# A two-layer encoder trunk: 96 token slots per expert instead of 128, a layer's first transposes by halves, and the last gathers in another order

## The chip, the cores and the metric

The kernel runs on one core of a Trainium2 chip. The metric is the device time of one execution in microseconds. Before the change it was 1234.43 us in the median of three runs (1230.85 to 1236.85). Engines are named as in the profile: PE is TensorE's matmul, PEld its load of the stationary operand, DVE VectorE, ACT ScalarE, POOL GpSimd, SP the engine that issues the loads of weights.

## What is computed

512 tokens of 1024 features pass two layers. Each adds an attention branch (layer 0 neighbourhood attention, layer 1 differential attention) and then a mixture of 16 experts, of which each token takes two:

```python
hid = jax.nn.silu(xb @ w_gate[e]) * (xb @ w_up[e])     # 1024 -> 512, twice
return hid @ w_down[e]                                 # 512 -> 1024
...
y = jnp.zeros_like(xt).at[slot_tok].add(ys * slot_w[:, None].astype(ys.dtype))
```

The router picks one group of four experts for a token and two experts in it, so 1024 (token, expert) pairs fall on 16 experts, 64 on the average, and how many fall on one is known only at run time. The arithmetic is float32; the kernel splits every operand into a rounded high part and the rest, and makes a product of three fp32r matmuls (high by high, high by low, low by high).

## The kernel before, in words

**Trunk.** The 512 tokens are four tiles (TT = 4) of 128 rows, `x[:, t, :]`. A layer begins with the product of x (1024 features, two halves b of four blocks of 128) and the QKV weights, in six column chunks of 512. For chunk 0 PE first transposes x, eight 128x128 blocks per tile (`transpose_h`, L1824; a half is four blocks and fills one PSUM bank), ACT copies a bank rounded (`turned`, L922), DVE subtracts that from the bank for the low part (`hT_low`, L1314), and then `project_half` (L1852) runs 12 matmuls of 512 columns per tile and half into bank 4 + t.

**Experts.** Every expert owns 128 slots, one per partition. DVE marks which token has which slot (`hits`, L1637), PE turns that into a list of token rows per slot (L2161) and gate weights (L2169). POOL gathers the rows of expert e by an indirect DMA into `xg` (L814; the first one at L817), PE transposes them (`transpose_x`, L2179, eight blocks), ACT and DVE make high (L1209) and low (L1646) of them. The transposed tokens are the stationary operand, 128 features by 128 slots; the weights stream past as 512 columns. An expert is 24 matmuls for gate and 24 for up (`up`, L2195), four transposes of the hidden rows (L2203) and 24 matmuls for down (`down`, L2220), each a separate group. ACT rounds each 1 MB half of the weights (L1160), DVE subtracts (L1548), and SP refills the ring as PE ends with a half. PE's order is written out: gate(e), up(e), transpose_x(e + 1), down(e - 1), transpose_hid(e).

**Putting back.** ACT scales the result (L1188) and writes 128 rows of 4 KB into `y_rows` (L1191), for experts 0 to 13. When the last of these is written, POOL adds rows of `y_rows` into x by eight indirect DMAs that accumulate (L828), one for each tile and choice: the first choices of tiles 0 to 2, the second choices of tiles 0 and 1, the first choice of tile 3, the second choices of tiles 2 and 3. A second choice of a tile waits until the first choice of that tile has landed (`rows_added[t]`). Tokens whose choice is expert 14 or 15 read a row of zeros instead. The results of experts 14 and 15 don't pass through memory: PE adds them by a product with a matrix of picks (L2300) into eight banks, two for each tile (`SUM_BANK`), and DVE adds these sums to a tile when both its gathers have landed (`last_add`, L1782, which raises `x_done`). Layer 1 then starts with the transposes of x; its first products wait for `x_done` too, since they go to banks 4 to 7, which hold the sums of tiles 2 and 3.

**If an expert has more tokens than slots.** A counter of the fullest expert goes to each engine; above 128 (`fullest(...) > P`) a branch runs further blocks of 128 slots for every expert. Evaluated on its inputs, the reference's router gives its fullest expert 79 tokens in layer 0 and 84 in layer 1. Experts 14 and 15 together get 145 of the 1024 pairs in layer 0 and 128 in layer 1.

## Time and profile before

| what | value |
|---|---|
| median of the runs | 1234.43 us |
| profiled execution, device time | 1234.09 us |
| its span | 1231.9 us |
| PE busy | 1154.6 us, 94% of the span |
| PEld busy | 927.8 us, 75% |
| DVE busy | 842.1 us, 68% |
| ACT busy | 765.3 us, 62% |
| POOL busy | 259.2 us, 21% |
| share of the chain that ended last: PE | 84% |
| share of that chain: DMA | 6% |

The device time of the profiled execution is 2.2 us longer than its span, which is what lies around the traced instructions. "Busy" counts an engine's own instructions; the chain that ended last says which of them the end waited for. PE runs at a granted clock, which the profile shows per stretch: 1.00 is 2.4 GHz, 0.50 is 1.2 GHz.

### The profile page before, as it was taken

The numbers are of one execution on the slowest core, as the hardware profiler recorded it, in microseconds if no ns is written. First come the engines' busy times: TensorE is split into PE (matmuls) and PEld (weight loads), VectorE is DVE, ScalarE is ACT, GpSimd is POOL, SyncE is SP. The second block draws the span as 40 slices with busy tenths as digits, with TensorE's granted clock in tenths as the row PEclk, the third lists the DMA queues.
The fourth block names the chain that finished last, engine by engine and source line by source line (L and its number), as shares of the span: only waits on it lengthen the run. The fifth ranks groups of instructions, "written<-read, shape, count | busy, mean of one in ns | idle before, by whom it ended". The sixth has DMA issues, their size and how long they took to land.

```text
span 1231.9 us, 17215 instructions
## 1 busy us (share of the span) xinstructions
PE 1154.6 (94%) x5900; PEld 927.8 (75%) x5900; DVE 842.1 (68%) x1065; ACT 765.3 (62%) x1013; POOL 259.2 (21%) x248
## 2 busy tenths in 40 slices
PE   6999999896999999999899998998969999999995
PEld 5788766585788888888788885666858888888884
DVE  3533176546799888988633325887377999888982
ACT  5534376616397887788444535786255877887771
POOL 1604465002021001100500071321021111101113
PEclk9999999897899999999999999999979999999998
DMA  9642233075699999998943230100837999999969
GB/s 296 183 152 81 85 105 90 9 272 201 211 374 395 398 394 381 396 378 315 201 156 135 93 143 16 46 30 8 329 152 276 379 385 398 395 395 376 394 230 203
DMA packets 130886, 291.23 MB, mean 236 GB/s; under 512 B 14488, under 2 KB 20776, under 8 KB 130832
## 3 DMA queue, kind: packets, MB, share of 16 engines
q1 hardware_dynamic: 113552, 253.07, 56.8%
q0 software_dynamic: 7072, 17.34, 6.1%
q10 hardware_dynamic: 10208, 20.11, 4.2%
q8 instruction: 33, 0.54, 0.2%
q14 instruction: 21, 0.17, 0.0%
HBM read 277.35 MB, written 21.52 MB: 243 GB/s over the span
## 4 chain that ended last, share of the span: by engine, by line
PE 84%; DMA 6%; DVE 4%; ACT 3%; issue 2%; POOL 1%; SPq 0%; ACTq 0%; POOLq 0%; DVEq 0%
PE psum L1852 29%; PE psum L2195 27%; PE psum L2220 12%; DMA x<-y_rows,slot_of 3%; PE psum L2179 2%; PE psum L2048 2%; PE psum L1984 2%; PE psum L1889 1%; PE psum L1956 1%; PE psum L2064 1%; PE psum L1968 1%; PE psum L2055 1%; PE psum L1824 1%; PE psum L2203 1%; DMA y_rows<-work 1%
## 5 line engine op out<-in xcount | busy, mean ns | idle before, releaser
L2195 PE MATMUL psum<-ring_rounded,work_rounded 128*128 128x512 f32 x480 | 188.3, 392 | 0.0
L1852 PE MATMUL psum<-ring_rounded,hT_rounded 128*128 128x512 f32 x448 | 171.4, 395 | 4.5 <-DVE h_rounded L1314 4.5
L1852 PE MATMUL psum<-work_rounded,hT_rounded 128*128 128x512 f32 x448 | 175.6, 392 | 0.0
L1852 PE MATMUL psum<-work_rounded,h_rounded 128*128 128x512 f32 x416 | 162.4, 390 | 0.0
L2220 PE MATMUL psum<-down_hi_rounded,work_rounded 128*128 128x512 f32 x480 | 156.0, 395 | 0.0
L1548 DVE TENSOR_TENSOR ring_rounded<-ring,down_hi_rounded 128x2048 fp32r<-128x2048 f32 x60 | 134.8, 2287 | 28.7 <-ACT down_hi_rounded L1160 28.7
L1548 DVE TENSOR_TENSOR ring_rounded<-ring,hT_rounded 128x2048 fp32r<-128x2048 f32 x64 | 143.8, 2283 | 0.0
L1548 DVE TENSOR_TENSOR ring_rounded<-ring,h_rounded 128x2048 fp32r<-128x2048 f32 x64 | 143.6, 2282 | 0.0
L1160 ACT ACTIVATE h_rounded<-ring 128x2048 fp32r<-128x2048 f32 x64 | 119.4, 1918 | 10.1 <-PE psum L2195 5.7
L1299 DVE SCALAR_TENSOR_TENSOR ring_rounded<-ring,small,work_rounded 128x512 fp32r<-128x512 f32 x88 | 61.7, 764 | 87.6 <-ACT work_rounded L903 87.6
L1160 ACT ACTIVATE hT_rounded<-ring 128x2048 fp32r<-128x2048 f32 x64 | 118.9, 1905 | 0.0
L811 POOL COPY tok_one<-tok_row 128x1 int32 x30 | 31.1, 1037 | 405.6 <-PE psum L2179 405.6
L1160 ACT ACTIVATE down_hi_rounded<-ring 128x2048 fp32r<-128x2048 f32 x60 | 111.3, 1907 | 0.0
L2195 PEld LDWEIGHTS psum<-ring_rounded,work_rounded 128*128 128x128 f32 x480 | 91.1, 190 | 18.1
L2220 PEld LDWEIGHTS psum<-down_hi_rounded,work_rounded 128*128 128x128 f32 x480 | 90.2, 188 | 17.8
L1852 PEld LDWEIGHTS psum<-ring_rounded,hT_rounded 128*128 128x128 f32 x448 | 85.2, 191 | 22.2 <-DVE h_rounded L1314 4.8
L2220 PE MATMUL psum<-ring_rounded,work_rounded 128*128 128x512 f32 x256 | 99.8, 390 | 0.0
L1852 PEld LDWEIGHTS psum<-work_rounded,hT_rounded 128*128 128x128 f32 x448 | 84.4, 188 | 19.3 <-issue 1.9
L903 ACT ACTIVATE work_rounded<-ring,small 128x512 fp32r<-128x512 f32 x88 | 56.3, 714 | 64.9 <-issue 59.8
L2195 PE MATMUL psum<-h_rounded,work_rounded 128*128 128x512 f32 x240 | 93.6, 390 | 0.0
L2195 PE MATMUL psum<-h_rounded,xT_low_rounded 128*128 128x512 f32 x240 | 93.5, 390 | 0.0
L1852 PEld LDWEIGHTS psum<-work_rounded,h_rounded 128*128 128x128 f32 x416 | 78.2, 188 | 16.3
(227 smaller groups left out, 2168.8 us busy)
## 6 DMA issues: line engine op xcount, KB each, us to landing
ring<-in_moe_w_gate SPq DMA_DIRECT2D x64, 1024.0 KB, 10.7
ring<-in_moe_w_up SPq DMA_DIRECT2D x64, 1024.0 KB, 12.4
ring<-in_moe_w_down SPq DMA_DIRECT2D x64, 1024.0 KB, 12.7
y_rows<-work ACTq DMA_DIRECT2D x28, 512.0 KB, 6.8
ring<-in_na_w_qkv SPq DMA_DIRECT2D x12, 1024.0 KB, 9.5
ring<-in_diff_w_qkv SPq DMA_DIRECT2D x12, 1024.0 KB, 7.4
ring<-in_na_w_o SPq DMA_DIRECT2D x4, 1024.0 KB, 6.2
h_rows<-h ACTq DMA_DIRECT2D x8, 512.0 KB, 4.9
```

The source lines that it names most:

```text
L811: pool.tensor_copy(tok_one[:], tok_row[:, bass.ds(e, 1)]).then_inc(pool_step, 1)
L903: act.activation(rounded(w_hi_of(layer, c, b)[:, at]), half_chunk(layer, s, b)[:, at], ACT.Copy, scale=gain_col[:, layer, 4 * b + k:4 * b ...
L1160: act.activation(rounded(hi_unit(kind, b, e)), raw_unit(layer, odd, kind, b), ACT.Copy).then_inc(unit_hi, 1)
L1299: dve.scalar_tensor_tensor(rounded(raw), raw, gain_col[:, layer, 4 * b + k:4 * b + k + 1], read_rounded(w_hi_of(layer, c, b)[:, at]), ALU. ...
L1548: dve.tensor_tensor(rounded(raw), raw, read_rounded(hi_unit(kind, b, e)), ALU.subtract).then_inc(unit_split, 1)
L1824: ins = pe.transpose(psum[:, to, k * P:(k + 1) * P], x[:, t, at:at + P], ident)
L1852: ins = pe.matmul(bank(b0 + t), rounded(l), rounded(r[:, k, :]), start=b == 0 and k == 0 and n == 0, stop=b == 1 and k == 3 and n == 2)
L1984: ins = pe.matmul(psum[n * HD:(n + 1) * HD, 7, tiles[0] * P:tiles[0] * P + w], na_v[:, m, k, n * HD:(n + 1) * HD], na_pT[:, n, at:at + w], ...
L2048: pe.matmul(bank((4, 2)[t % 2] + c), qk[at:at + HD, 0, t * P:(t + 1) * P], qk[at:at + HD, 1, :], start=True, stop=True).then_inc(scores_fu ...
L2179: ins = pe.transpose(psum[:, 4 + b, k * P:(k + 1) * P], xg[:, at:at + P], ident)
L2195: ins = pe.matmul(bank(to), rounded(l[:, k, :]), rounded(r), start=k == 0 and n == 0, stop=k == KD - 1 and n == 2)
L2220: ins = pe.matmul(bank(to + n), rounded(l[:, k, :]), rounded(r), start=k == 0 and m == 0, stop=k == KF - 1 and m == 2)
```

## The change

- **96 slots.** `SLOTS = 96` replaces 128 wherever slots are counted. The stationary operand of all matmuls of the experts has 96 columns instead of 128 and their results 96 partitions; the streamed operand still has 512 columns. The transposes of gathered rows and of hidden rows stream 96 columns instead of 128. Copies of transposed tokens (ACT, DVE) have 384 columns instead of 512, a gather fetches 96 rows, a write of `y_rows` is 384 KB instead of 512 KB. The overflow branch is taken above 96, and then runs four further blocks of 128 instead of three.
- **x turned by halves.** In the first chunk of each layer the transposes go half by half: the first halves of tiles 0 and 1, then products and transposes in turn. A half needs one bank, so ACT's `turned` and DVE's `hT_low` take a half too. The explicit wait of the first products on `x_done` (3, 3, 4, 4) is gone.
- **Other banks for the last sums.** `SUM_BANK` is (0, 4, 2, 6): tile 1's sums lie in banks 4 and 5, where the first products of tiles 0 and 1 go.
- **Last gathers by choice.** All four first choices, then all four second choices.
- **Empty rows skipped.** The gathers' bound is one row lower, so that rows of experts 14 and 15 are out of bounds and are skipped.

```diff
@@ -40,10 +40,11 @@
 FAR = 1e30
 NO_TOKEN = SEQ
 BLOCKS = SEQ // P
-MORE = BLOCKS - 1
+SLOTS = 96
+MORE = -(-(SEQ - SLOTS) // P)
 FAR_ROW = 1 << 20
 GATHERED = NE - 2
...
@@ -324,31 +326,33 @@
-        hits = [hits_all[:, a] for a in range(2)]
+        hits = [hits_all[:, a, :, 0:SLOTS] for a in range(2)]
-        SUM_BANK = (0, 2, 4, 6)
+        SUM_BANK = (0, 4, 2, 6)
@@ -412,6 +416,10 @@
 
         def bank(b, w=CH):
             return psum[:, b, 0:w]
+
+        def slots(b, w=CH):
+
+            return psum[0:SLOTS, b, 0:w]
 
 
...
@@ -808,28 +816,30 @@
 
-                pool.indirect_dma_start(xg, None, h_rows, bass.IndirectOffsetOnAxis(ap=tok_row[:, 0:1], axis=0),
+                pool.indirect_dma_start(xg[0:SLOTS], None, h_rows,
+                                        bass.IndirectOffsetOnAxis(ap=tok_row[0:SLOTS, 0:1], axis=0),
                                         bounds_check=SEQ - 1, oob_is_err=False).then_inc(xg_loaded, 16)
                 with pool.Fori(0, NE - 1) as i, seen.turns(i, NE - 1, {pool_step: 1}):
                     gather(i + 1)
 
                 pool.wait_ge(slots_ready, layer + 1)
                 pool.wait_ge(y_written, 16 * GATHERED * (layer + 1) + 16)
-                for a, tiles in ((0, (0, 1, 2)), (1, (0, 1)), (0, (3,)), (1, (2, 3))):
-                    for t in tiles:
+                for a in range(2):
+                    for t in range(TT):
                         if a:
                             pool.wait_ge(rows_added[t], 32 * layer + 16)
                         pool.indirect_dma_start(x[:, t, :], None, y_rows,
                                                 bass.IndirectOffsetOnAxis(ap=slot_of[:, a * TT + t:a * TT + t + 1], axis=0),
-                                                bounds_check=ZERO_ROW, compute_op=ALU.add).then_inc(rows_added[t], 16)
-
-                with pool.If(fullest(pool, layer) > P):
+                                                bounds_check=ZERO_ROW - 1, oob_is_err=False, compute_op=ALU.add).then_inc(rows_added[t], 16)
+
...
@@ -1178,36 +1195,36 @@
-                    act.dma_start(y_rows[bass.ds(e * P, P)], y_sb).then_inc(y_written, 16)
+                    act.dma_start(y_rows[bass.ds(e * SLOTS, SLOTS)], y_sb[0:SLOTS]).then_inc(y_written, 16)
...
@@ -1634,26 +1652,26 @@
                 for a in range(2):
-                    dve.tensor_tensor(hits[a], iota.unsqueeze(1).to_broadcast([P, TT, P]), bc(rank_of[:, a], P),
+                    dve.tensor_tensor(hits[a], iota[:, 0:SLOTS].unsqueeze(1).to_broadcast([P, TT, SLOTS]), bc(rank_of[:, a], SLOTS),
...
@@ -1782,14 +1800,19 @@
                     dve.tensor_tensor(x[:, t, :].rearrange("p (n c) -> p n c", n=2), psum[:, SUM_BANK[t]:SUM_BANK[t] + 2, :],
                                       x[:, t, :].rearrange("p (n c) -> p n c", n=2), ALU.add).then_inc(x_done, 1)
 
-                for t in range(TT - 1):
-                    last_add(t)
+                last_add(0)
+                last_add(1)
                 if layer == 0:
-                    hT_low(1, 0)
-                last_add(TT - 1)
+                    hT_low(1, 0, 0)
+                    hT_low(1, 1, 0)
+                last_add(2)
                 if layer == 0:
-                    for t in range(1, TT):
-                        hT_low(1, t)
+                    hT_low(1, 2, 0)
+                last_add(3)
+                if layer == 0:
+                    hT_low(1, 3, 0)
+                    for t in range(TT):
+                        hT_low(1, t, 1)
 
 
         @block.tensor
...
@@ -1816,8 +1839,8 @@
                     pe.wait_ge(x_mixed, TT * (n - 1) + t + 1)
-                for b in range(2):
-                    to = 2 * (t % 2) + b
+                for b in halves:
+                    to = 2 * (t % 2) + b if n % 2 else 2 * b + t % 2
...
@@ -1907,19 +1930,29 @@
             for layer in range(2):
 
 
-                ahead = 2
-                for t in range(ahead):
-                    transpose_h(2 * layer, t)
-                for t in range(TT):
-                    for b in range(2):
-                        wait_read(2 * (t % 2) + b)
-                    if layer:
-                        pe.wait_ge(x_done, (3, 3, 4, 4)[t])
-                    project_half(layer, 0, 0, 0, t, TT)
-                    if t + ahead < TT:
-                        transpose_h(2 * layer, t + ahead)
-                for t in range(TT):
-                    project_half(layer, 0, 0, 1, t, TT)
+                def turn(t, b):
+                    transpose_h(2 * layer, t, halves=(b,))
+
+                def first_products(t, b):
+                    wait_read(2 * b + t % 2)
+                    project_half(layer, 0, 0, b, t, TT)
+
+                turn(0, 0)
+                turn(1, 0)
+                first_products(0, 0)
+                turn(2, 0)
+                first_products(1, 0)
+                turn(3, 0)
+                first_products(2, 0)
+                turn(0, 1)
+                first_products(3, 0)
+                turn(1, 1)
+                first_products(0, 1)
+                turn(2, 1)
+                first_products(1, 1)
+                turn(3, 1)
+                first_products(2, 1)
+                first_products(3, 1)
...
@@ -2158,7 +2191,7 @@
-                        ins = pe.matmul(bank(6, NE), hits[a][:, t, :], tok_hot[a][:, t, :],
+                        ins = pe.matmul(slots(6, NE), hits[a][:, t, :], tok_hot[a][:, t, :],
                                         start=a == 0 and t == 0, stop=a == 1 and t == TT - 1)
...
@@ -2176,7 +2209,7 @@
-                            ins = pe.transpose(psum[:, 4 + b, k * P:(k + 1) * P], xg[:, at:at + P], ident)
+                            ins = pe.transpose(psum[:, 4 + b, k * SLOTS:(k + 1) * SLOTS], xg[0:SLOTS, at:at + P], ident[0:SLOTS, 0:SLOTS])
                         ins.then_inc(x_turned, 1)
...
@@ -2192,7 +2225,7 @@
-                            ins = pe.matmul(bank(to), rounded(l[:, k, :]), rounded(r),
+                            ins = pe.matmul(slots(to), rounded(l[:, k, :]), rounded(r),
                                             start=k == 0 and n == 0, stop=k == KD - 1 and n == 2)
...
@@ -2200,7 +2233,7 @@
                     for k in range(KF):
-                        ins = pe.transpose(psum[:, 1, k * P:(k + 1) * P], hid[:, k * P:(k + 1) * P], ident)
+                        ins = pe.transpose(psum[:, 1, k * SLOTS:(k + 1) * SLOTS], hid[0:SLOTS, k * P:(k + 1) * P], ident[0:SLOTS, 0:SLOTS])
...
```

Three places of the programs' order, each before and after. First TensorE at the end of layer 0's experts and the start of layer 1: the last row of `add_up`, the transposes of x (`psum<-cst,x`) and the first products; the rows between repeat two matmuls on the high part (`hT_rounded`) and one on the low (`h_rounded`).

```order
L2300 MATMUL psum<-down_hi_rounded,first_hi_rounded 128x512 x32
L1824 MATMUL psum<-cst,x 128x128 x16
L1852 MATMUL psum<-ring_rounded,hT_rounded 128x512 x2
L1852 MATMUL psum<-ring_rounded,h_rounded 128x512
...
L1824 MATMUL psum<-cst,x 128x128 x8
L1852 MATMUL psum<-ring_rounded,hT_rounded 128x512 x2
...
L1824 MATMUL psum<-cst,x 128x128 x8
```

And the same place in the changed program:

```order
L2333 MATMUL psum<-down_hi_rounded,first_hi_rounded 128x512 x32
L1847 MATMUL psum<-cst,x 128x128 x8
L1875 MATMUL psum<-ring_rounded,hT_rounded 128x512 x2
L1875 MATMUL psum<-ring_rounded,h_rounded 128x512
...
L1847 MATMUL psum<-cst,x 128x128 x4
L1875 MATMUL psum<-ring_rounded,hT_rounded 128x512 x2
...
L1847 MATMUL psum<-cst,x 128x128 x4
```

The first products now come behind eight transposes instead of 16, and four instead of eight stand between further groups of 12 matmuls; there are six such groups of four instead of two of eight.

Second VectorE at the same place, its last adds (`x<-psum,x`) and the low parts of transposed x (`h_rounded<-psum,hT_rounded`), before:

```order
L1736 UNCONDITIONAL_BRANCH
L1782 TENSOR_TENSOR x<-psum,x 128x1024 x3
L1314 TENSOR_TENSOR h_rounded<-psum,hT_rounded 128x512 x2
L1782 TENSOR_TENSOR x<-psum,x 128x1024
L1314 TENSOR_TENSOR h_rounded<-psum,hT_rounded 128x512 x6
```

After:

```order
L1754 UNCONDITIONAL_BRANCH
L1800 TENSOR_TENSOR x<-psum,x 128x1024 x2
L1330 TENSOR_TENSOR h_rounded<-psum,hT_rounded 128x512 x2
L1800 TENSOR_TENSOR x<-psum,x 128x1024
L1330 TENSOR_TENSOR h_rounded<-psum,hT_rounded 128x512
L1800 TENSOR_TENSOR x<-psum,x 128x1024
L1330 TENSOR_TENSOR h_rounded<-psum,hT_rounded 128x512 x5
```

The low parts of the first halves of tiles 0 and 1 moved ahead of the third last add, which in the row before stood in front of every low part.

Third TensorE at the start of an expert stage (lists of tokens, gate weights, transposes of the first gathered rows, first gate products), before:

```order
L2161 MATMUL psum<-tok_hot,hits 128x16 x8
L2169 MATMUL psum<-small,hits 128x16 x8
L2179 MATMUL psum<-cst,work 128x128 x8
L2195 MATMUL psum<-first_hi_rounded,work_rounded 128x512
L2195 MATMUL psum<-ring_rounded,work_rounded 128x512
L2195 MATMUL psum<-first_hi_rounded,xT_low_rounded 128x512
```

After:

```order
L2194 MATMUL psum<-tok_hot,hits 96x16 x8
L2202 MATMUL psum<-small,hits 96x16 x8
L2212 MATMUL psum<-cst,work 128x96 x8
L2228 MATMUL psum<-first_hi_rounded,work_rounded 96x512
L2228 MATMUL psum<-ring_rounded,work_rounded 96x512
L2228 MATMUL psum<-first_hi_rounded,xT_low_rounded 96x512
```

The number of instructions is the same; the result of a transpose is 128x96, that of a product 96x512, and the matmuls for lists and gates have 96 rows of results.

## Rows read from the trace of the kernel before

**Rows 1.** Page: the chain that ended last, by line, share of the span
```profile
PE psum L1852 29%; PE psum L2195 27%; PE psum L2220 12%; DMA x<-y_rows,slot_of 3%; PE psum L2179 2%; PE psum L2048 2%; PE psum L1984 2%; PE psum L1889 1%; PE psum L1956 1%; PE psum L2064 1%; PE psum L1968 1%; PE psum L2055 1%; PE psum L1824 1%; PE psum L2203 1%; DMA y_rows<-work 1%
```

**Rows 2.** Chain of waits, one expert of the MoE loop: start, length, engine and line, instructions
```profile
435.48 10.92 PE psum L2195 x48
446.39 0.87 PE psum L2179 x8
447.27 5.46 PE psum L2220 x24
```

**Rows 3.** Windows: length, busy PE, PEld, DVE, ACT, POOL (instructions), PE clock, DMA share, GB/s
```profile
386.40:404.90 18.50, 18.50 (x89) 15.43 (x88) 16.59 (x11) 15.06 (x13) 1.98 (x2) 1.00 1.04 398
534.00:552.50 18.50, 18.50 (x89) 15.36 (x88) 16.58 (x12) 14.24 (x12) 1.96 (x2) 1.00 1.04 380
612.90:618.80 5.90, 5.90 (x16) 4.63 (x17) 2.42 (x3) 0.00 (x0) 0.00 (x0) 0.50 0.65 184
```

**Rows 4.** DMA issues, 386-405 and 536-555 us: KB each, median us from issue to landing
```profile
ring<-in_moe_w_gate SPq DMA_DIRECT2D x2, 1024.0 KB, 10.4
...
ring<-in_moe_w_gate SPq DMA_DIRECT2D x2, 1024.0 KB, 17.3
```

**Rows 5.** PE timeline, start of layer 1: start, busy, line, shapes, count, [idle before, releaser]
```profile
606.40 1.91 PE L1824 MATMUL psum<-cst,x 128*128 128x128 f32 x16
612.86 1.19 PE L1852 MATMUL psum<-ring_rounded,hT_rounded 128*128 128x512 f32 x2 [4.54 <-DVE h_rounded L1314]
```

**Rows 6.** Chain of waits, from the MoE of layer 0 to layer 1's first products
```profile
601.40 8.84 DMA x<-y_rows,slot_of
...
610.34 1.22 DVE x L1782
611.56 1.21 DVE h_rounded L1314 x2
...
612.86 5.46 PE psum L1852 x12
...
619.51 2.73 PE psum L1852 x12
```

**Rows 7.** DMA queue of the gathers, last 36 us: packets, MB, share of 16 engines
```profile
q0 software_dynamic: 1152, 4.19, 66.1%
```

**Rows 8.** Timeline of PE, first products of layer 0 MoE
```profile
316.24 0.63 PE L2195 MATMUL psum<-first_hi_rounded,xT_low_rounded 128*128 128x512 f32 x1
316.67 0.63 PE L2195 MATMUL psum<-first_hi_rounded,work_rounded 128*128 128x512 f32 x1
```

**Rows 9.** Timeline of PE, attention of layer 1, change of form
```profile
762.37 1.13 PE L2048 MATMUL psum<-work 64*128 64x512 f32 x4
763.43 0.66 PE L2055 MATMUL psum<-cst,h 128*128 128x128 f32 x4
```

**Rows 10.** Loads of the stationary operand by line: ns minimum/median/maximum, columns in the form
```profile
L1874 PEld LDWEIGHTS psum<-hT,wr x128: 105/110/111, 287.4 to 903.7; 128*32 128x32 f32 x128
...
L2195 PEld LDWEIGHTS psum<-ring_rounded,work_rounded x480: 187/188/333, 315.4 to 1197.8; 128*128 128x128 f32 x160
```

**Rows 11.** Chain of waits, attention of layer 0, eight head pairs' products
```profile
162.28 2.31 PE psum L1984 x24
```

**Rows 12.** The same line's matmuls by form
```profile
L1984 PE MATMUL psum<-work,h x192: 272/379/687, 162.2 to 240.7; 128*64 128x256 f32 x128, 128*64 128x128 f32 x64
```

**Rows 13.** Timeline of PE, start of layer 0's MoE
```profile
304.42 1.88 PE L2161 MATMUL psum<-tok_hot,hits 128*128 128x16 f32 x8 [2.51 <-DVE hits L1637]
...
312.72 1.94 PE L2179 MATMUL psum<-cst,work 128*128 128x128 f32 x8 [1.00 <-DMA work<-h_rows,tok_row]
```

**Rows 14.** Timeline of DVE, start of layer 0's MoE
```profile
303.08 1.28 DVE L1637 TENSOR_TENSOR hits<-cst,small 128x512 fp32r<-128x512 f32 x2
...
314.48 0.69 DVE L1646 TENSOR_TENSOR xT_low_rounded<-psum,work_rounded 128x512 fp32r<-128x512 f32 x1 [2.00 <-ACT work_rounded L1209]
```

**Rows 15.** Chain of waits, last write of y_rows in layer 1
```profile
1188.91 6.50 DMA y_rows<-work
```

More of the change, by code:

```diff
@@ L73 @@
 _at = 0
-for _name, _w in [("ident", P), ("before", P), ("ones", P), ("iota", P), ("first_row", NE), ("falling4", 4),
+for _name, _w in [("ident", P), ("before", P), ("ones", P), ("iota", P), ("first_row", NE), ("tile_row", TT), ("falling4", 4),
                   ("falling16", 16), ("token", TT), ("mask", 512),
@@ L652, in _ @@
                     load(1, 0, qkv_use(1, 0, 0), cols(qkv_w[1], 0), KD)
-                with sp.If(fullest(sp, layer) > P):
+                with sp.If(fullest(sp, layer) > SLOTS):
                     sp.wait_ge(unit_used, UNITS * (layer + 1))
@@ L915, in square, with turned @@
                 act.activation(squares, x[:, t, :], ACT.Square, accum_out=sumsq[:, t:t + 1]).then_inc(squared, 1)
-            def turned(t):
-                for b in range(2):
-                    at = 2 * (t % 2) + b
-                    full(at)
-                    act.activation(rounded(hT[:, 4 * b:4 * b + 4, t * P:(t + 1) * P]),
-                                   bank(at).rearrange("p (k n) -> p k n", k=4), ACT.Copy).then_inc(hT_hi_ready, 1)
-                    seen.next(bank_read[at])
+            def turned(t, b):
+                at = 2 * b + t % 2
+                full(at)
+                act.activation(rounded(hT[:, 4 * b:4 * b + 4, t * P:(t + 1) * P]),
+                               bank(at).rearrange("p (k n) -> p k n", k=4), ACT.Copy).then_inc(hT_hi_ready, 1)
+                seen.next(bank_read[at])
             def norm_and_write(layer):
@@ L1180, in silu_of @@
                     act.wait_ge(unit_used, nth(GATE, e) + (done + 2))
-                    act.activation(silu, bank(0), ACT.Silu).then_inc(silu_ready, 1)
+                    act.activation(silu[0:SLOTS], slots(0), ACT.Silu).then_inc(silu_ready, 1)
                 def results(e):
@@ L1245, in _ @@
                 y_high(1, 6)
-                with act.If(fullest(act, layer) > P):
+                with act.If(fullest(act, layer) > SLOTS):
                     act.wait_ge(y_written, 16 * GATHERED * (layer + 1) + 16)
@@ L1735, in _ @@
                 y_low(1, 6)
-                with dve.If(fullest(dve, layer) > P):
+                with dve.If(fullest(dve, layer) > SLOTS):
                     further = mo[layer]
@@ L2168, in _ @@
                     for t in range(TT):
-                        ins = pe.matmul(bank(7, NE), hits[a][:, t, :].bitcast(F32), gate_hot[a][:, t, :],
+                        ins = pe.matmul(slots(7, NE), hits[a][:, t, :].bitcast(F32), gate_hot[a][:, t, :],
                                         start=a == 0 and t == 0, stop=a == 1 and t == TT - 1)
@@ L2254, in _ @@
                 down(NE - 1, 1, first=True, to=6)
-                with pe.If(fullest(pe, layer) > P):
+                with pe.If(fullest(pe, layer) > SLOTS):
                     further = mo[layer]
```

117 lines of the change are left out of this document (65 added, 52 removed).

## The prediction

> **What bounds the kernel now.** I read the page first: its chain that ended last lies by far the most on three lines of TensorE, the QKV and output products (L1852) and the experts' up and down products (L2195, L2220), and 3% of it is the gathers into x [rows 1]. Then the chain inside the expert loop: 48 + 24 matmuls of 0.2275 us and eight transposes of 0.109 us follow each other without a gap [rows 2]; with four more transposes of the hidden rows an expert is 72 x 0.2275 + 12 x 0.109 = 17.7 us. The windows agree: PE is busy in 18.50 of 18.50 us at the full clock early and late in the loop, while ACT and DVE have room [rows 3]. So what the change takes off PE in the loop comes off the end, as long as the weights keep up. They nearly don't: the DMA engines are full (share 1.04) [rows 3], and a gate load lands 10.4 us after its issue early and 17.3 us late in the loop [rows 4], so there is less slack with every expert.
>
> Between the layers PE is not the bound. Ahead of its first products of layer 1 it stands idle for 4.54 us behind DVE [rows 5], DVE behind the last add, this behind the gathers; when they start the granted clock is 0.50, and 12 matmuls take 5.46 us where the next 12 take 2.73 [rows 3, 6]. At the very end the gathers alone count: in the last 36 us their queue takes 66.1% of the 16 engines, which is 23.8 us for 1024 rows of 4 KB [rows 7]; the queue's other 128 packets carry next to nothing, since 1024 rows are already 4.19 MB.
>
> **The experts' matmuls, part by part.** The 2304 products (2 layers x 16 experts x 72) keep 512 streamed columns. At half clock one takes 0.43 us [rows 8], which is 512 columns at 1.2 GHz; it goes by columns, and the stationary side doesn't show. I take no change. From both sides: at the full clock 512 columns would be 0.2133 us, and 0.2275 is measured, 14 ns over. If all of that came with the stationary columns, 96 would save a quarter, 3.5 ns or 8 us in all; if all 14 ns went, 32 us, of which the weights would let through perhaps 14 (about 7 us of slack for the last expert of a layer, read from how the landings lag). On the other side, where L2048 runs with a stationary operand in 64 rows, four matmuls in two pairs take 1.06 us up to the next line, against 4 x 2 x 0.109 = 0.87 for their columns by the price of a transpose [rows 2, 9]: 0.19 us over, some 95 ns for each fresh load. At 95 ns for each of the 2304 that is 219 us. The row nearest to the changed form is the present one, 128 rows by 128 columns, so nothing stands in the sum.
>
> Here a rule speaks against the change. A load of 32 columns takes 110 ns and one of 128 columns 188 ns [rows 10]: 0.81 ns a column on a fixed part, no drop at 128, so I estimate 162 ns for 96, still under a matmul's 227. The Trainium skill (TensorE: Matmul & The Clock Gate, "Weight-path perf modes — Fast Weight Load (FWL) and DoubleRow") has a fast load of the stationary operand only where it has exactly 128 columns and isn't FP32. By that rule, if fp32r counted as not FP32, 96 columns would lose it, and with four times the estimated 162 ns 2304 loads would stick out by some 420 ns each. The rows show no fast load that could be lost; I give it its place among the rivals.
>
> **The transposes.** Each streams 128 columns now and 96 then. That time goes by streamed columns is seen in L1984: eight pairs of matmuls of 256 columns and four of 128 (two of a pair side by side in the array) take 2.31 us [rows 11, 12]; less 4 x 0.109 that is 0.234 for 256 columns against 0.109 for 128. So 96 columns cost 82 ns, 27 less. In layer 0, 15 x 8 + 16 x 4 = 184 of them lie on PE's path behind the first eight: 184 x 27 = 5.0 us. In layer 1 those count that stand before the result of expert 13, which releases the gathers: 15 x 8 + 14 x 4 = 176, 4.8 us. Unless they shrink, nothing of this comes.
>
> **Start of an expert stage, twice.** Two hits of together 1.28 us go from 512 to 384 columns: 0.27. Eight matmuls with 128-column loads and hardly a column to stream take 1.88 us [rows 13], so they go by the load: a quarter is 0.47, taken 0.43. Eight transposes at half clock take 1.94 us; ACT starts after four, 0.21. One copy of ACT and one of DVE (0.69 us) [rows 14]: 0.24. Sum 1.15 a layer; bounds 0.5 and 1.5.
>
> **Between the layers.** Rows of experts 14 and 15 are skipped: 145 of 1024, 23.8 x 145 / 1024 = 3.4 us less for the queue, 2.9 of them before the seventh gather. That one lands at 610.25 now [rows 6] and would land at 607.3, the sixth at 604.8 and the eighth at 609.9, counted from the same write of `y_rows`. In the new order the sixth is tile 1, complete, and the wait of tile 3's second choice on its first is long over. The first products now need tiles 0 and 1 alone: last add of tile 1 (1.22) until 606.0, PE free of the picks at 606.4 now [rows 5] and 0.2 sooner then, eight transposes 0.9, a copy of ACT and of DVE 0.6 each (1.21 for two on the chain [rows 6]), partly beside each other: first product at 608.1, for 612.86. Idle of PE falls from 4.5 to about 1; the clock then stays up or falls a shorter while. If it stays, 2.7 for the half-clock products and 0.3 for the transposes between them come on top: 3.5 + 3.0 = 6.5. I take 6.0; bounds 2.7 (the clock falls all the same, and the sixth gather is later than I think) and 6.9. Tile 2 and tile 3 are late next, but 12 products of 2.73 us stand before each.
>
> **The end.** The last write of `y_rows` takes 6.50 us on the chain [rows 15] among the weight loads; with a quarter less of it between 0 and 1.6, taken 0.8. Then the gathers: 128 rows fewer, 23.8 x 128 / 1024 = 3.0. Order changes little here, since the queue is full in any order and x must be complete. Bounds 2 and 4.2.
>
> **Start of the kernel.** Half the transposes stand before the first products, the others come later with more switches between forms; a loss of 0.4, bounds 0.9 gained and 1 lost.
>
> **Sum.** Layer 0: 1.15 + 5.0 + 6.0 = 12.15. Layer 1: 1.15 + 4.8 + 0.8 + 3.0 = 9.75. Less 0.4: 21.5 us. The profiled execution took 1234.09 us (span 1231.9 and 2.2 around it), 0.3 under the median; 1234.09 - 21.5 = 1212.6 us. With the terms' bounds 1206 to 1219.
>
> **The rivals.**
> 1. *The transposes don't shrink* (chance 0.11): their stationary operand, the gathered rows, still has 128 columns. For it: PEld is as long as 128 columns make it. Against it: 0.109 us a transpose is less than a load takes, and L1984's streams show a price by columns. 9.8 + 0.4 us go: 1222.8 us. The Trainium skill (TensorE: Matmul & The Clock Gate, "Part 4: PE-mode transpose") holds that the latency of reading dominates a single transpose; the row of eight in 0.87 us shows that it overlaps here.
> 2. *The gathers bring nothing* (0.07): a skipped row still costs its descriptor's place, so the end keeps its 3.0 us, and between the layers tiles 0 and 1 land 2.5 us later: 1218 us, 1221 if the clock falls too.
> 3. *Fewer stationary columns also shorten the products* (0.07): 8 to 14 us more, 1199 to 1205 us.
> 4. *Slower: a 96-column stationary operand isn't fetched beside the running product* (0.10). Place: L2195 and L2220. For it: a change of form costs 95 ns at L2048, and that load too would have fitted behind its matmul; the fast-load rule above gives the same sign. Against it: loads of 32 and of 128 columns cost by their size [rows 10]. At 95 ns each 1212.6 + 219 = 1432 us. If only four switches of form per expert paid it, 32 x 4 x 0.095 = 12 us, 1225. It decides the sign from 21.5 / 2304 = 9 ns a product.
> 5. *The weights become the bound* (0.04): PE gains 0.33 us an expert, and the DMA engines only their share of the shorter write. If half of the transposes' gain is lost: 1217 us.
>
> That the overflow branch is taken is excluded by the counts, 79 and 84 tokens against 96 slots.
>
> **How the numbers follow.** My forecast has the remaining 0.61. About 6 us (0.5%) can be told from no change. Faster by more, under 1228: the forecast, 1, 2, 3, 5 and a little of 4, less 0.06 for an unknown cost that eats most of the gain: 0.85. Slower: most of 4, with what I have not thought of, 0.09. Within: 0.06. Range 1202 to 1225: below the lower end lies a part of rival 3, above the upper most of 4.
>
> **What would show it.** Eight transposes near 0.66 us, and 17.4 us an expert: the transposes. 48 products still 10.92 us: no change of the products. First product of layer 1 with about 1 us of idle ahead and a granted clock of 1.00 throughout: the new order. Gathers' queue near 20.8 us in the last stretch: the skipped rows. I am wrong if 48 products take over 11.4 us, or if an idle of PE on DVE or ACT appears late in the loop.

## The result

The changed kernel takes 1229.33 us in the median of 20 runs (1227.7 to 1232.19); the kernel before 1236.33 us in 20 runs, the three of the section on the time before among them. The ratio is 0.9947, with a 95% interval of 0.9939 to 0.9955: faster by 0.5%, some 7 us, where 21.5 were forecast. 1229.33 lies above the predicted range. The profiled execution took 1229.37 us, 1227.2 of them span, against 1231.9 of span before. So the two traces differ by 4.7 us and not by 7: the traced execution of the kernel before (1234.09 us) was 2.2 us under the median of its 20 runs.

The page after: TensorE's busy time and the chain that ended last, by line (to be set beside [rows 1]).

```profile
PE 1154.8 (94%) x5900; PEld 857.3 (70%) x5900; DVE 829.9 (68%) x1065; ACT 754.6 (61%) x1013; POOL 282.6 (23%) x248
...
PE psum L2228 29%; PE psum L1875 28%; PE psum L2253 14%; PE psum L2081 2%; PE psum L2212 2%; PE psum L2017 2%; PE psum L1912 1%; PE psum L1989 1%; PE psum L2097 1%; PE psum L2001 1%; PE psum L2088 1%; PE psum L1847 1%; DMA x<-y_rows,slot_of 1%; PE psum L2236 1%; POOL x L838 1%
```

Here the reader is to see what did not move: PE is busy for as long as before (1154.6 us then), although 384 of its transposes became shorter. Gathers into x went from 3% of the chain to 1%.

Where the time went is read by laying the two traces side by side: the same TensorE instruction, its start after less its start before. The table gives that lag at eight places, in us; what a stretch gained or lost is the difference between two lines.

| place | lag after | change in the stretch |
|---|---|---|
| chunk 1 of layer 0's QKV running steadily (40 us before) | +8.2 | +8.2 |
| layer 0's attention and router done | +8.8 | +0.6 |
| first expert running, full clock | +7.7 | -1.1 |
| last down product of layer 0 | +7.5 | -0.2 |
| chunk 1 of layer 1's QKV | +1.5 | -6.0 |
| layer 1's router done | +1.6 | +0.1 |
| layer 1's last down product | +1.1 | -0.5 |
| end of the span | -4.7 | -5.8 |

Three stretches are not what was forecast: the first 40 us (0.4 lost by forecast, 8.2 measured), the two expert loops (9.8 gained by forecast, 0.2 and about nothing measured) and the end (3.8 by forecast, 5.8 measured). The 0.6 us lost in layer 0's attention were not followed up.

**The first stretch.** Chain of waits after, from the last transposes of the first chunk on (start, length, engine and line, instructions):

```profile
33.56 0.45 PE psum L1847 x4
...
34.04 0.60 ACT hT_rounded L931
34.63 1.04 ACT work L925 x2
...
38.25 0.44 ACT work L925
...
40.34 0.73 ACT work_rounded L913
...
41.09 2.75 DVE ring_rounded L1316 x4
...
43.98 4.07 PE psum L1875 x10
```

ScalarE copies the last half (L931), then takes the four squares for layer 0's norm (L925, 34.6 to 39.4 us), and only then rounds the weights of chunk 1 (L913); VectorE makes their low part, and PE starts chunk 1 at 43.98 us. The same engine before, from its timeline: the squares stood there too, but the last transposes were 13 us earlier.

```profile
20.94 1.09 ACT L922 ACTIVATE hT_rounded<-psum 128x512 fp32r<-128x512 f32 x2 [2.56 <-PE psum L1824]
...
24.37 1.05 ACT L915 ACTIVATE work<-x 128x1024 f32<-128x1024 f32 x1
...
30.18 2.56 ACT L903 ACTIVATE work_rounded<-ring,small 128x512 fp32r<-128x512 f32 x4 [0.94 <-POOL small L686]
```

And PE's idle time after, from its timeline; in the stretch behind it the window gives a mean clock of 0.62:

```profile
43.98 0.47 PE L1875 MATMUL psum<-work_rounded,hT_rounded 128*128 128x512 f32 x1 [4.49 <-DVE ring_rounded L1316]
```

```profile
43.90:48.40 4.50, 4.42 (x13) 3.50 (x14) 2.84 (x5) 4.50 (x9) 4.41 (x3) 0.62 1.00 376
```

**The expert loop.** One expert in the chain of waits, to be set beside [rows 2]:

```profile
442.96 11.13 PE psum L2228 x48
454.09 0.66 PE psum L2212 x8
454.75 5.55 PE psum L2253 x24
```

The eight transposes take 0.66 instead of 0.87 us, 82.5 ns each, as forecast. But 48 products take 11.13 instead of 10.92 and 24 take 5.55 instead of 5.46: 72 of them 0.30 us more, against 12 x 27 ns = 0.32 us less. An expert still takes 17.67 us. The loads of the stationary operand did shorten ([rows 10]: 187 ns at least, 188 in the median):

```profile
L2228 PEld LDWEIGHTS psum<-ring_rounded,work_rounded x480: 160/162/280, 322.0 to 1198.9; 128*96 128x96 f32 x160
```

PE's timeline after shows what the products do. Their starts are 0.23 or 0.24 us apart, in the trace's records 228 to 236 ns and never the same for long; before they stood 225 to 228 ns apart, nearly all 226 or 227, from about the sixth product behind the transposes on:

```profile
449.06 0.39 PE L2228 MATMUL psum<-h_rounded,work_rounded 128*96 128x512 f32 x1
449.29 0.40 PE L2228 MATMUL psum<-ring_rounded,work_rounded 128*96 128x512 f32 x1
449.52 0.40 PE L2228 MATMUL psum<-h_rounded,xT_low_rounded 128*96 128x512 f32 x1
449.76 0.40 PE L2228 MATMUL psum<-h_rounded,work_rounded 128*96 128x512 f32 x1
449.99 0.39 PE L2228 MATMUL psum<-ring_rounded,work_rounded 128*96 128x512 f32 x1
```

**Between the layers and at the end.** Chain of waits after, at the start of layer 1 (beside [rows 6]), then the first product's row in PE's timeline (beside [rows 5]) and the window, which gives 1.00 as the clock, where [rows 3] had 0.50:

```profile
614.13 0.45 PE psum L1847 x4
...
615.23 0.70 DVE h_rounded L1330
...
615.98 3.04 PE psum L1875 x12
619.02 0.44 PE psum L1847 x4
619.46 2.77 PE psum L1875 x12
```

```profile
615.98 0.72 PE L1875 MATMUL psum<-ring_rounded,hT_rounded 128*128 128x512 f32 x2 [0.97 <-DVE h_rounded L1330]
```

```profile
616.00:619.20 3.20, 3.20 (x16) 2.63 (x17) 1.65 (x2) 0.72 (x2) 0.77 (x2) 1.00 0.27 45
```

PE idles 0.97 us here, and its first 12 products take 3.0 instead of 5.5 us. At the end the last write of `y_rows` takes 5.30 us on the chain ([rows 15]: 6.50), and the gathers' queue in the last 31 us (beside [rows 7]) 0.679 x 31 = 21.0 us instead of 23.8:

```profile
1189.85 5.30 DMA y_rows<-work
```

```profile
q0 software_dynamic: 1152, 3.67, 67.9%
```

### The profile page after: what moved, and what is told of

Its sections match the earlier page's. It is cut to its first block, busy times and chain, and to the rows that moved or that the text cites. A ratio compares the mean times of both kernels' runs of the same rounds, so it can differ in the third digit from the quotient of the medians.

```text
span 1227.2 us, 17216 instructions
## 1 busy us (share of the span) xinstructions
PE 1154.8 (94%) x5900; PEld 857.3 (70%) x5900; DVE 829.9 (68%) x1065; ACT 754.6 (61%) x1013; POOL 282.6 (23%) x248
## 4 chain that ended last, share of the span: by engine, by line
PE 86%; DVE 4%; ACT 3%; DMA 3%; issue 2%; POOL 1%; SPq 0%; ACTq 0%; POOLq 0%; DVEq 0%
PE psum L2228 29%; PE psum L1875 28%; PE psum L2253 14%; PE psum L2081 2%; PE psum L2212 2%; PE psum L2017 2%; PE psum L1912 1%; PE psum L1989 1%; PE psum L2097 1%; PE psum L2001 1%; PE psum L2088 1%; PE psum L1847 1%; DMA x<-y_rows,slot_of 1%; PE psum L2236 1%; POOL x L838 1%
## 5 line engine op out<-in xcount | busy, mean ns | idle before, releaser
L2228 PE MATMUL psum<-ring_rounded,work_rounded 128*96 128x512 f32 x480 | 190.8, 397 | 0.0
L2253 PE MATMUL psum<-down_hi_rounded,work_rounded 128*96 128x512 f32 x480 | 156.8, 397 | 0.0
L819 POOL COPY tok_one<-tok_row 96x1 int32 x30 | 29.7, 990 | 383.3 <-PE psum L2212 383.3
L1316 DVE SCALAR_TENSOR_TENSOR ring_rounded<-ring,small,work_rounded 128x512 fp32r<-128x512 f32 x88 | 62.0, 767 | 82.6 <-ACT work_rounded L913 82.5
L2228 PEld LDWEIGHTS psum<-ring_rounded,work_rounded 128*96 128x96 f32 x480 | 78.8, 164 | 32.8
L2253 PE MATMUL psum<-ring_rounded,work_rounded 128*96 128x512 f32 x256 | 100.3, 392 | 0.0
L2253 PEld LDWEIGHTS psum<-down_hi_rounded,work_rounded 128*96 128x96 f32 x480 | 77.4, 161 | 31.5
L2228 PE MATMUL psum<-h_rounded,xT_low_rounded 128*96 128x512 f32 x240 | 94.8, 395 | 0.0
L2228 PE MATMUL psum<-h_rounded,work_rounded 128*96 128x512 f32 x240 | 94.5, 394 | 0.0
L913 ACT ACTIVATE work_rounded<-ring,small 128x512 fp32r<-128x512 f32 x88 | 56.4, 717 | 60.6 <-issue 58.4
```

What stands on the lines that cost most here:

```text
L819: pool.tensor_copy(tok_one[0:SLOTS], tok_row[0:SLOTS, bass.ds(e, 1)]).then_inc(pool_step, 1)
L913: act.activation(rounded(w_hi_of(layer, c, b)[:, at]), half_chunk(layer, s, b)[:, at], ACT.Copy, scale=gain_col[:, layer, 4 * b + k:4 * b ...
L1316: dve.scalar_tensor_tensor(rounded(raw), raw, gain_col[:, layer, 4 * b + k:4 * b + k + 1], read_rounded(w_hi_of(layer, c, b)[:, at]), ALU. ...
L2228: ins = pe.matmul(slots(to), rounded(l[:, k, :]), rounded(r), start=k == 0 and n == 0, stop=k == KD - 1 and n == 2)
L2253: ins = pe.matmul(slots(to + n), rounded(l[:, k, :]), rounded(r), start=k == 0 and m == 0, stop=k == KF - 1 and m == 2)
```

## The experiments

The experiments ran in three groups of four (1 to 4, 5 to 8, 9 to 12), each group on another chip, and the kernel before beside each, 1235.5 to 1236.8 us in the median. Where an experiment starts from "squares moved", it is the changed kernel with the edit of the first.

**1. Squares ahead of the second halves.**

```diff
-                    for t in range(TT):
-                        turned(t, 1)
                     for t in range(TT):
                         act.wait_ge(x_loaded[t], 16)
                         square(0, t)
+                        turned(t, 1)
```

> The changed kernel, with ScalarE's four squares of layer 0 (1.24 us each) put one ahead of each copy of a second half of x, instead of all behind the last copy. The changed kernel's trace has the first products of chunk 1 idle for 4.49 us and then at half clock, 8.2 us behind the kernel before. Theory 'queue': ScalarE's weights of chunk 1 stood behind the squares, and these behind the last copy (34.0 us). Then the rounding of chunk 1's weights starts near 35 instead of 40.3 us, the idle goes, and some 6.5 us with it: 1222.5 to 1223.5 against 1229.3. What stays of the 8.2 us (about 1.7) is half clock and unsettled products. Rival 'transposes': the later transposes and the clock cost it; then under 1 us is gained.

1222.24 us (1221.57 to 1223.23); ratio to the kernel before 0.9886 (0.987 to 0.9903). ScalarE's timeline:

```profile
33.80 0.60 ACT L931 ACTIVATE hT_rounded<-psum 128x512 fp32r<-128x512 f32 x1 [1.58 <-PE psum L1846]
...
34.39 2.57 ACT L913 ACTIVATE work_rounded<-ring,small 128x512 fp32r<-128x512 f32 x4
```

The rounding of chunk 1's weights starts at 34.4 instead of 40.3 us, PE has no idle row there any more, and 7.1 us are gained. The theory of the queue holds, the rival falls. Of the first stretch's 8.2 us 1.6 stay: that is the lag of chunk 1 now, and 0.8 of it PE's first wait for x (4.07 us, 3.26 in the kernel before). Layer 0's first expert product starts at 315.11 us, 0.1 ahead of the kernel before, since the start of the expert stage makes up 2.0 us to that point.

**2 to 4. Which property of the stationary operand costs the 4.3 ns.** The step between the blocks of transposed tokens (96 or 128 elements) and the columns that a product takes (96 or 128) were set apart. In all of them the transposes stream 96. The edit for a step of 128 and 128 columns:

```diff
-        xT = work[:, 1024:1024 + KD * SLOTS].rearrange("p (k n) -> p k n", k=KD)
+        xT = xT_over
...
-                            ins = pe.transpose(psum[:, 4 + b, k * SLOTS:(k + 1) * SLOTS], xg[0:SLOTS, at:at + P], ident[0:SLOTS, 0:SLOTS])
+                            ins = pe.transpose(psum[:, 4 + b, k * P:k * P + SLOTS], xg[0:SLOTS, at:at + P], ident[0:SLOTS, 0:SLOTS])
...
-                            ins = pe.matmul(slots(to), rounded(l[:, k, :]), rounded(r),
+                            ins = pe.matmul(bank(to), rounded(l[:, k, :]), rounded(r),
```

> The changed kernel, but transposed tokens lie 128 apart, and the experts' products take 128 stationary columns, 96 real and 32 left over (their rows of the result are not used); the transposes still stream 96. In the changed kernel a product takes 231.7 ns in the mean (before 227.5) and jumps between 224 and 236. Theory 'columns': a load of 96 columns doesn't fall into the rhythm that one of 128 does; then 227.2 ns again, 2304 x 4.3 = 9.9 us faster less about 1 us for wider copies at the start of the two stages: 1220 to 1221. Theory 'pitch': it is the 384-byte step between blocks; the same here. Theory 'switch': it is the 96-column transposes between the groups; no change, 1229 or 0.5 slower.

The third takes 96 of the columns at that step:

```diff
-                            ins = pe.matmul(bank(to), rounded(l[:, k, :]), rounded(r),
+                            ins = pe.matmul(slots(to), rounded(l[:, k, 0:SLOTS]), rounded(r),
```

> As the kernel with 128 columns at a step of 128, but only the 96 real columns are taken as the stationary operand. 'Columns': product stays at 231 to 232 ns with its jumps, 1229 to 1230. 'Pitch': 227 ns, 1220 to 1221. 'Switch': no change from the changed kernel.

The fourth takes 128 columns from blocks 96 apart:

```diff
-                            ins = pe.matmul(slots(to), rounded(l[:, k, :]), rounded(r),
+                            ins = pe.matmul(bank(to), rounded(l[:, k * SLOTS:k * SLOTS + P]), rounded(r),
```

> The changed kernel with blocks 96 apart, but 128 columns taken from each, so that the last 32 are the next block's first (their rows of the result are not used); the first products of an expert wait for both halves of the tokens. 'Columns': 227 ns, 1219.5 to 1221. 'Pitch': 231 to 232 ns, 1229 to 1230. 'Switch': 231 to 232 ns.

By time: 1229.59, 1229.40 and 1232.86 us against 1229.33, so none was faster, which neither theory had said. By the chain of waits, 48 products, in this order (the first behind the transposes is in it):

```profile
443.56 10.96 PE psum L2228 x48
```

```profile
444.03 11.04 PE psum L2228 x48
```

```profile
443.39 11.15 PE psum L2241 x48
```

Only 128 columns at a step of 128 come back to the old rhythm: 226 to 227 ns from the tenth product on. 96 columns at that step alternate between 228, 229, 231 and 232 ns, and 128 columns at a step of 96 jump between 224 and 241. So "switch" falls, since the short transposes stood in all three; "columns" and "pitch" each have half of it: both must be the full 128. The length of the load doesn't decide: it is 188 ns in the second and in the fourth. Why the fourth is 3.5 us slower still than the changed kernel was not followed up.

Why the second brought nothing is in the trace as well. Its loop became 3.6 and 4.3 us shorter (layers 0 and 1, first to last product, 281.4 and 280.8 us for 285.0 and 285.2). But between the layers PE waited for tiles 0 and 1 and then ran at half clock: from the end of the picks to the end of 96 products of the first chunk it is 32.0 us, 26.8 in the changed kernel, so 5.2 us went there. Its first 25 us were 1.5 us longer as well, with x landing later. Both are taken up by the next two.

**5. Both edits.**

> Squares moved as in the first experiment, and 128 stationary columns at a step of 128. That step alone brought the products back to 227 ns for most of a group and an expert from 17.66 to 17.48 us, but nothing in all: between the layers tile 1 came 2.7 us later, PE idled 3.2 us and ran at half clock. Theory 'DMA': the weights use up the engines, so a faster PE meets the same last write and gathers; then 1221 to 1223, no better than the squares alone (1222.2). Rival 'chance': that gap was one execution's; then 1216 to 1218.

1219.34 us (1218.49 to 1221.74), ratio 0.9861 (0.9839 to 0.9882): 2.9 us under the first experiment, though the two intervals overlap; no kernel of the study but the ninth has a median as low. It lies between the two expectations. What the loop gave (3.1 and 3.6 us against the first experiment) came through to less than half. The trace is that of the longest of its four runs, 1221.74 us. In it PE waits 6.76 us for x at the start (4.07 in the first experiment), and chunk 1 runs 2.0 us later for it. PE's timeline at the start of layer 1 shows the other part, two stretches of idle time behind the last adds:

```profile
606.65 0.66 PE L1846 MATMUL psum<-cst,x 128*128 128x128 f32 x4 [0.52 <-DVE x L1799]
...
609.12 1.11 PE L1846 MATMUL psum<-cst,x 128*128 128x128 f32 x4 [1.81 <-DVE x L1799]
```

and ScalarE's waits in layer 0's loop have a row that the first experiment doesn't have (line waited for: us in total, times, longest):

```profile
ACT hT_rounded L1176 <- DMA ring<-in_moe_w_gate: 3.4, 3, 1.4
```

Here the weights' landings are waited for, layer 0's last `y_rows` write takes 6.45 us (4.67 in the first experiment), and the gathers end later against PE: from the end of the picks to the end of 96 products it is 29.7 us instead of 26.8. That fits the theory of the DMA, but the faster products alone don't bring it. The ninth kernel's trace, with the same products, has one wait of 0.7 us for these weights, a write of 5.27 us and no gap, 26.8 us. The twelfth's, with products of 229 ns, has the waits (3.3 us in three), a write of 6.80 us and 30.9 us. So the gap comes in some executions and not in others, which is nearer to "chance"; what decides it stays open.

**6. The same with the gathers in the old order.**

> As the one before with the last gathers in the order of the kernel before (tile 1 complete with the fifth gather, not the sixth), rows still skipped. 'DMA': the first products of layer 1 need tiles 0 and 1 alone, tile 1 is complete some 2.5 us sooner, the clock stays up: 4 to 5 us between the layers, nothing at the end: 1217 to 1218.5. If the place in the queue doesn't matter: 1221 to 1223.

1226.81 us (1223.09 to 1228.19), 7.5 us slower than the fifth. Both expectations missed, in the direction too. In its trace tile 1 was complete with an earlier gather, but PE's first product came hardly sooner (3.3 instead of 3.9 us behind the picks), and the first chunk took longer. The larger loss lay at the end, where 34.5 us passed from the first gather to the end of the span, against 31.4.

**7. Rows not skipped** (squares moved).

```diff
-bounds_check=ZERO_ROW - 1, oob_is_err=False, compute_op=ALU.add
+bounds_check=ZERO_ROW, oob_is_err=False, compute_op=ALU.add
```

> Squares moved, 96 slots, but tokens of experts 14 and 15 read the row of zeros again (1024 rows instead of 879 and 896). If a skipped row frees its time in the queue: 3.0 us more at the end, and between the layers up to 5 (tile 1 comes 2.5 us later, half clock): 1226 to 1230 against 1222.2. If a skipped row costs like any other: 1222.

1223.96 us (1222.27 to 1226.06): 1.7 us slower than with skipping by the medians, though the runs overlap. In the trace, of its longest run, 32.9 us pass from the first gather of layer 1 to the end, 30.8 in the first experiment and 30.0 to 32.1 in the nine kernels with 96 slots that skip rows in the new order. So a skipped row frees time at the end, some 1 to 3 us with 2 as the likeliest, where 3.0 were forecast. Between the layers, from the picks to the end of 96 products, it is 29.2 us in this trace, 26.8 in the first experiment and 32.9 in the kernel before: without any skipping the new order, the halves and the banks bring 3.7 us there.

**8. 128 slots** (squares moved, `SLOTS = 128`).

> Squares moved, everything of the change but the 96: 128 slots. An expert then takes 17.69 us as before against 17.66, and the start of an expert stage 1.1 us more. If that is all that the 96 slots give: 3 to 5 us more than 1222.2, so 1225 to 1227. By the sum of my prediction (transposes 9.8, start 2.3, write 0.8) they would have given 13: 1235.

1228.30 us (1226.49 to 1228.81): 6.1 us slower than with 96. So that is what the 96 slots give, half of what the sum had. The loop is the old one, and no slower for it:

```profile
448.38 0.87 PE psum L2211 x8
449.26 5.46 PE psum L2252 x24
455.16 10.92 PE psum L2227 x48
```

First to last product of layer 0's loop is 284.3 us here and 284.8 in the first experiment. The two traces are 4.6 us apart, as this one is of the shortest of its runs: 1.3 us lie at the start of layer 0's expert stage, 0.3 at layer 1's, and 3.0 behind the last product, in the last write (7.08 us for 5.33) and from the first gather on (31.9 us for 30.8).

**9. Layer 0's first chunk as before** (with 128 columns at a step of 128).

> 128 stationary columns at a step of 128, and layer 0's first chunk in the order of the kernel before: x turned tile by tile, the squares behind it as there (layer 1 by halves, as in the change). Theory: the halves are worth nothing in layer 0, where x is there before the weights; besides the queue of ScalarE they cost about 1 us (later transposes, half clock). Then 1217.5 to 1219, under the 1219.3 of the kernel with squares moved and 128 columns. If only the squares' place counted: 1219 to 1220.

1219.32 us (1216.96 to 1221.78): not to be told from the fifth. Two of its runs took 1217 us and two 1221.5 to 1221.8, these with a lower mean granted clock (0.972 and 0.973, the others 0.975 and 0.976). The trace is of the run of 1217.1 us, and the gap between the layers isn't in it. Whether the halves cost anything in layer 0 once the squares are moved stays open.

**10. Gathers in the old order** (squares moved, 96 slots).

> Squares moved, 96 slots, and the last gathers in the order of the kernel before, rows still skipped. With 128 columns that order cost 7.5 us, 3 to 4 of them behind the first gather of layer 1, as the last second choice is issued only when tile 3's first choice has landed. If that is the order's own price: 1225 to 1227 against 1222.2, 3 to 4 of it at the end. My prediction gave the order nothing at the end: 1222.

1225.75 us (1225.28 to 1226.23): 3.5 us slower. POOL's timeline at the end, the last two gathers:

```profile
1204.20 1.54 POOL L838 DMA_INDIRECT x<-y_rows,slot_of  x1 [0.30 <-issue]
1212.71 1.55 POOL L838 DMA_INDIRECT x<-y_rows,slot_of  x1 [6.96 <-DMA x<-y_rows,slot_of]
```

The last second choice waits 6.96 us for tile 3's first choice, which in the old order is issued sixth; in the changed kernel it is issued 0.54 us behind its predecessor:

```profile
1212.08 1.55 POOL L838 DMA_INDIRECT x<-y_rows,slot_of  x1 [0.54 <-issue]
```

33.5 us pass from the first gather to the end instead of 30.8. From 1212.7 to 1216 us, behind the landing of tile 3's first choice, the DMA engines' share is 0.84 and 0.67; in the first experiment it stays at 1.01 to 1.05 until the last gather has landed. The order has a price of its own, about 2.7 us of it at the end.

**11. Layer 1's first chunk as before** (squares moved): tiles turned whole, `SUM_BANK` (0, 2, 4, 6), and on TensorE

```diff
+                        if layer:
+                            pe.wait_ge(x_done, (3, 3, 4, 4)[t])
```

> Squares moved, 96 slots, new order of gathers, rows skipped, but layer 1's first chunk as in the kernel before: tiles turned whole, sums in banks 0, 2, 4, 6, first products wait for tile 2's last add and the third for tile 3's. If halves and banks gave the 6 us between the layers: idle of PE above 3 us, half clock, 1226 to 1228. If skipping and order of the gathers gave them: 1222 to 1223.5.

1223.19 us (five runs, 1222.24 to 1230.45; ratio 0.9917, 0.9886 to 0.9948), which can't be told from 1222.24, nor by its interval from 1226. PE's first product of layer 1:

```profile
611.33 0.70 PE L1866 MATMUL psum<-ring_rounded,hT_rounded 128*128 128x512 f32 x2 [2.10 <-DVE h_rounded L1324]
```

2.10 us of idle instead of 0.97, and the 12 products behind it take 3.0 us: the clock stays up. From the picks to the end of 96 products it is 27.7 us, so in this execution skipping and order give 5.2 of the 6.1 us, and halves and banks add 0.9. With the seventh experiment, where halves, banks and order give 3.7 without skipping, the two overlap: each has most of the gain without the other. I had built the sum on both together. Two of the five runs, 1226.14 and 1230.45 us, had a lower mean granted clock (0.973 and 0.971, the others 0.975 to 0.977). They left no trace, so whether the clock falls between the layers in some executions without the halves isn't shown.

**12. 112 columns** (squares moved, step of 128). 

> Squares moved, blocks at a step of 128, and 112 of the columns taken as the stationary operand. At that step 128 columns settle at 227 ns and 96 don't (230 to 231). If only the full 128 settle: 229 to 232 ns; if it is a matter of a load that is long enough: 227. By the time alone (1219 to 1222) this can't be told; the products' distances in the trace tell it.

One run, 1223.09 us. Its 48 products:

```profile
453.14 11.02 PE psum L2227 x48
```

They don't settle either: 226, 229 and 232 ns, or 225, 230 and 231, come round again and again. A load takes 174 ns here, between the 162 of 96 columns and the 188 of 128. Per product of the chain's 48: 230.0 ns with 96 columns, 229.6 with 112, 228.3 with 128 at this step.

## Why the prediction was wrong, step by step

- **What bounds the kernel.** Right: PE in the loop, the gathers between the layers and at the end.
- **The sum.** The terms' bounds add up to 1209 to 1220 us (1234.09 less 24.8 and less 14.5), not to 1206 to 1219; the measured time lies outside either.
- **The transposes.** Right in price, 82.5 ns for 82. Rival 1 falls. The Trainium skill (TensorE: Matmul & The Clock Gate, "Part 4: PE-mode transpose") puts the latency of reading first for a single transpose; eight in 0.66 us show that in a row they go by their columns here.
- **The products: the first step that failed.** "I take no change" was put beside ends of 14 ns gained and 95 ns lost. Measured are 4.3 ns lost in the loop (11.13 for 10.92 us), and 2304 x 4.3 ns = 9.9 us is as much as the transposes give. The direction was that of rival 4, at a twentieth of its price and under its 9 ns; its mechanism, a load that isn't hidden, is not what the runs show: the load became shorter, and the products lost their even distance. Loads of 96, 112 and 128 columns take 162, 174 and 188 ns, in even steps, so no fast load was lost either. Rival 3 had the direction wrong. I had taken 128 rows by 128 columns as the row nearest to the changed form and overlooked that the steady distance itself might belong to that form. The Trainium skill (TensorE: Matmul & The Clock Gate, "LDWEIGHTS (loading the stationary operand)") has a load take its columns divided by 1.2 in ns, from which I estimate 80 ns for 96. Measured are 162 ns, and 0.81 ns a column between 96 and 128 (188 less 162, over 32): the slope agrees, the size doesn't.
- **Start of the kernel: the second.** It is 7.8 us off, the loops 9.6. I counted the transposes that moved on PE, gave them 0.4 us, and set the bounds at 1 us. Measured 8.2. The part that I left out is the one that I asked of others: what is queued behind a waiting instruction. ScalarE's last copy of a half waits for PE's last transposes, 13 us later than before; behind it stood the squares, and behind these the weights of chunk 1. The first experiment gives 6.6 us of it back in the trace, 7.1 in the time.
- **Start of an expert stage.** 1.15 forecast, 1.1 measured in layer 0. In layer 1 the lag falls by 0.5 over start and loop.
- **Between the layers.** 6.0 forecast and 6.0 measured, first product behind 0.97 us of idle, for "about 1", at full clock. But the number is in part luck, since I added up what overlaps: skipping and order alone give 5.2 us (eleventh experiment), order, halves and banks alone 3.7 (seventh), all together 6.1.
- **The end.** 3.8 forecast, 5.8 measured. The write shortened by 1.2 (0.8 forecast), the skipped rows give some 2 (3.0 forecast; rival 2 falls, but the seventh experiment has it within 1 to 3), and the order, to which I gave nothing "since the queue is full in any order", about 2.7 (tenth experiment). In the old order the last gather is issued 6.96 us late, and then the DMA engines' share falls to 0.67.
- **Rival 5, the weights.** As a cause of the missing time in the changed kernel it is out, since PE didn't get faster there. With the products mended, waits for weights are seen in the fifth kernel's trace; the ninth's has hardly any.

With both failed steps mended the sum comes nearer: forecast 1212.6, measured 1219.3 with squares moved and products at 227 ns, 17 us under the kernel before beside it. The trace, of a run of 1221.74 us, shows 2.9 us between the layers and 2.0 in x's landing at the start that the first experiment's doesn't have.

What stays open: why only the full 128 columns at a step of 128 elements settle; what opens the gap between the layers in some executions, the weights' transfers or something else; what the halves cost in layer 0 by themselves.

## What to carry to other kernels

When an instruction is moved later on one engine, follow it to every engine that waits for it, and read what stands behind that wait: four squares of ScalarE, free before, cost more than all that the slots gave. A tile that is smaller can be kept in its old frame: transposes of 96 columns into blocks of 128 keep both the short transposes and the even products. Where gathers wait for one another, issue all that wait for nothing first.

## What the runs showed that I had not expected

- The distance of fp32r products depends on the form of the stationary operand although its load is hidden: 226 to 227 ns, even, with 128 columns from blocks 128 apart; 225 to 233 with 112 from such blocks and 228 to 232 with 96; 224 to 236 with 96 from blocks 96 apart; 224 to 241 with 128 from blocks 96 apart. Fewer columns made a product longer, not shorter.
- After transposes the products need some products to become even: about six in the kernel before, about ten with transposes of 96 columns. With more switches in the first chunk, 12 products take 2.77 us, where 2.73 was the even price.
- PE's first products of an expert stage stayed at half clock for longer in the changed kernel, 322 to 328 us (below), where they had left it at 318.4 after 3.2 us in the kernel before ([rows 8] are two of those). By the lag the stage's start had given 1.9 us up to the transposes, and some 0.8 of them were lost again.

```profile
322.00:328.00 6.00, 6.00 (x15) 3.92 (x16) 6.00 (x5) 0.00 (x0) 2.94 (x1) 0.51 0.14 40
```
